# Two decoder layers on eight cores: projection units set between the tiles of the head, and each unit of a step split in two

**Trace summary.** How to read it: one execution, slowest core, us unless ns; L and a number is a source line. 1 busy time by engine, 2 the same in 40 slices (tenths; PEclk the granted TensorE clock), 3 DMA queues, 4 the chain that set the end, 5 groups by cost and what they waited for, 6 DMA issues and landing times.

```text
span 2203.9 us, 42736 instructions; the slowest of 8 cores (2189.7 to 2203.9 us)
## 1 busy us (share of the span) xinstructions
PE 1703.7 (77%) x13260; PEld 956.5 (43%) x13260; DVE 1174.0 (53%) x2097; ACT 1047.9 (48%) x2046; POOL 868.7 (39%) x1743
## 2 busy tenths in 40 slices
PE   0046778777777787777777777666999999999997
PEld 0023445445445444444454445442444444444443
DVE  1134566766756767656766666652664444444321
ACT  1253566676666666666666665652441111111111
POOL 5003445444444454345344444432233333333233
PEclk9987889888888888888988988877999999999999
DMA  4211111100000101001100000035456222222043
GB/s 91 78 58 20 21 20 21 21 1 2 2 1 2 20 2 21 2 1 21 21 1 2 1 2 2 14 65 135 139 143 111 39 39 39 39 39 39 1 153 115
DMA packets 37371, 84.96 MB, mean 39 GB/s; under 512 B 7712, under 2 KB 7968, under 8 KB 37152
## 3 DMA queue, kind: packets, MB, share of 16 engines
q0 software_dynamic: 20496, 37.82, 10.3%
q1 hardware_dynamic: 16656, 44.40, 6.2%
HBM read 103.24 MB, written 16.78 MB: 54 GB/s over the span
## 4 chain that ended last, share of the span: by engine, by line
PE 58%; issue 12%; ACT 10%; DVE 8%; POOL 4%; another core or an unknown queue 3%; DMA 2%; ACTq 0%; POOLq 0%; DVEq 0%; SPq 0%
PE psum L229 56%; DVE cacc L827 3%; ACT L559 3%; PE psum L230 2%; DVE U L827 2%; DMA AQ<-x 2%; POOL rk L1197 1%; DVE Mb L828 1%; ACT yT L559 1%; ACT yb L559 1%; ACT ex L559 1%; DMA wpost<-post_norm_w 1%; ACT X L559 1%; DVE rr L827 1%
## 5 line engine op out<-in xcount | busy, mean ns | idle before, releaser
L229 PE MATMUL psum<-h1T,hT 128*128 128x512 bf16 x2048 | 442.3, 379 | 5.0 <-DVE tmps L827 3.2
L827 DVE SCALAR_TENSOR_TENSOR cacc<-psum,gcw,cacc 128x512 f32<-128x512 f32 x384 | 286.0, 746 | 61.1 <-ACT cacc L559 49.6
L229 PEld LDWEIGHTS psum<-h1T,hT 128*128 128x128 bf16 x2048 | 200.2, 98 | 246.5 <-issue 5.3
L828 DVE TENSOR_TENSOR Mb<-psum,mask 128x512 bf16<-128x512 f32 x192 | 132.5, 690 | 258.2 <-PE psum L229 257.2
L229 PE MATMUL psum<-hT,yT 128*128 128x512 bf16 x1024 | 252.6, 393 | 13.5 <-DVE tmps L827 7.5
L559 ACT ACT_TABLE_LOAD x163 | 209.1, 1283 | 102.0 <-PE psum L229 90.6
L559 ACT ACTIVATE tmps<-psum 128x512 f32<-128x512 f32 x128 | 76.3, 597 | 358.8 <-PE psum L229 358.8
L827 DVE SCALAR_TENSOR_TENSOR U<-psum,E_l,U 128x512 bf16<-128x512 f32 x192 | 142.9, 744 | 73.5 <-PE psum L229 73.5
L559 ACT ACTIVATE cacc<-psum,gcw 128x512 f32<-128x512 f32 x128 | 87.8, 686 | 172.0 <-PE psum L229 162.7
L229 PEld LDWEIGHTS psum<-hT,yT 128*128 128x128 bf16 x1024 | 98.7, 101 | 127.4 <-issue 29.5
L828 DVE TENSOR_TENSOR sc_cu<-psum,tmps 128x512 f32<-128x512 f32 x64 | 44.3, 692 | 190.8 <-PE psum L229 186.1
(11 more groups left out here) (159 smaller groups left out, 3447.6 us busy)
## 6 DMA issues: line engine op xcount, KB each, us to landing
xr<-x SPq DMA_DIRECT2D x32, 512.0 KB, 4.2
hT<-w_sc POOLq DMA_DIRECT2D x64, 256.0 KB, 5.7
AQ<-x SPq DMA_DIRECT2D x16, 512.0 KB, 3.6
x<-xr SPq DMA_DIRECT2D x16, 512.0 KB, 5.0
out<-xr SPq DMA_DIRECT2D x16, 512.0 KB, 2.6
yT<-w_gdn POOLq DMA_DIRECT2D x16, 256.0 KB, 7.6
gw<-w_gdn POOLq DMA_DIRECT2D x16, 256.0 KB, 5.1
yT<-w_gate POOLq DMA_DIRECT2D x12, 256.0 KB, 6.3
```

What stands on the lines that cost most here:

```text
L229: mm = lambda out, l, r, start=True, stop=True: e.matmul(out, lhsT=l, rhs=r, start=start, stop=stop)
L827: stt = lambda o, a, s, b, op0, op1: e.scalar_tensor_tensor(out=o, in0=a, scalar=s, in1=b, op0=op0, op1=op1)
L828: tt = lambda o, a, b, op: e.tensor_tensor(out=o, in0=a, in1=b, op=op)
```

**Starting point.**

| what | value |
|---|---|
| time, median of 3 runs | 2216.9 us (2214.51 to 2218.12) |
| the profiled execution's time | 2205.46 us |
| its span on the slowest core | 2203.9 us |
| busy PE / DVE / ACT / POOL | 1703.7 / 1174.0 / 1047.9 / 868.7 us |
| 40 to 80 us | nothing on PE, DVE, ACT; DMA share 0.03 |
| 600 to 1000 us (steps) | PE 305.25, DVE 265.79, ACT 261.94, POOL 182.46 us busy, PE clock 0.86 |
| 1600 to 2204 us (after the steps) | PE 586.43 us busy of 604, PE clock 0.99 |
| one step, 817.9 to 855.5 us | thirteen waits of PE, 9.4 us together |

**Reference program.**

```python
h = rms_norm(x, pre_norm_w[0])
proj = h @ w_in                                   # 1024 -> 6176
qkv, z, b_logit, a_logit = split(proj, [4096, 6144, 6160])
qkv = silu(causal_depthwise_conv(qkv, conv_w))    # width 4
q, k, v = split(qkv, [1024, 2048])                # 8 heads of q and k, 16 of v
beta = sigmoid(b_logit)
g = -exp(a_log) * softplus(a_logit + dt_bias)
o = chunked_gated_delta_rule(l2(q), l2(k), v, g, beta)   # a scan over chunks
y = (rms_norm(o, norm_w) * silu(z)) @ w_out
x = x + rms_norm(y, post_norm_w[0])
```

**Change tried.**

- The head has four places for input tiles in place of two (`hx`), and SP issues the norm weight and the convolution weights after two tiles, the small gate parameters after eight tiles in place of four.
- The reciprocal root of the norm is computed on GpSimd (`norm_rstd`, a power) in place of ScalarE's root and VectorE's reciprocal; GpSimd's constants and weight loads are spread over the tiles.
- The gate logits of a tile are computed one tile later, and units 0 to 11 with their taps and SiLU stand between tiles 4 to 15; the rounds before step 0 have no units left. The barrier behind the head is gone; semaphores take its place.
- In a step each unit is two halves of four matmuls, placed in different gaps. Both `ktr(n, 1)` and `u_up(n, 6)` move to the next step's beginning, and exponents, `gg`, copies and GpSimd's work change places.

```diff
-        hx = [AQ[i][:].rearrange("p a b c -> p (a b c)").bitcast(F32) for i in range(2)]
+        hx = [AQ[i][:].rearrange("p a b c -> p (a b c)").bitcast(F32) for i in range(2)] + [
+            yfl[:, 12288 + i * 2048:14336 + i * 2048].bitcast(F32) for i in range(2)]
...
-            return u if n >= -3 and u < 8 * NW else None
+            return u if n >= 0 and u < 8 * NW else None
...
+            for t in range(NT):
+                norm_transposes(t)
+                if t > 0:
+                    gate_logits(t - 1)
+                if t >= 4:
+                    c_unit(t - 4, 0)
+                    c_unit(t - 4, 1)
+            gate_logits(NT - 1)
...
-            phase_end(e, 1)
             for n in range(-3, NSTEP + 3):
                 if 0 <= n - 1 < NSTEP:
                     ks(n - 1, 0)
+                    ktr(n - 1, 1)
                 if 0 <= n < NSTEP:
                     m_lv(n, 1)
                 if unit(n, 0) is not None:
-                    c_unit(unit(n, 0))
+                    c_unit(unit(n, 0), 0)
                 if 0 <= n < NSTEP:
                     pq_lv(n, 1)
+                if unit(n, 0) is not None:
+                    c_unit(unit(n, 0), 1)
...
                 if 0 <= n + 1 < NSTEP:
                     ee(n + 1, 0, 1)
-                    ee(n + 1, 1, 0)
...
                 if 0 <= n < NSTEP:
                     m_lv(n, 6)
+                if 0 <= n + 1 < NSTEP:
+                    ee(n + 1, 1, 0)
+                    ee(n + 1, 1, 1)
+                if 0 <= n < NSTEP:
+                    gg(n, 0)
                 if unit(n, 3) is not None:
-                    c_unit(unit(n, 3))
+                    c_unit(unit(n, 3), 0)
+                if 0 <= n < NSTEP:
+                    pq_lv(n, 6)
+                if unit(n, 3) is not None:
+                    c_unit(unit(n, 3), 1)
...
 # ScalarE
-            norm(0)
+            for t in range(NT + 2):
+                if t < NT:
+                    norm_square(t)
+                if 1 <= t <= NT:
+                    norm_copy(t - 1)
+                if 5 <= t <= 16:
+                    tap3(t - 5)
+                if t >= 6:
+                    silu(t - 6)
...
 # VectorE
-            norm(0)
+            for t in range(NT + 1):
+                if t < NT:
+                    norm_scale(t)
+                if 5 <= t <= 16:
+                    for k in range(3):
+                        tap(t - 5, k)
...
                 if 0 <= n - 2 < NSTEP:
                     yy(n - 2, 1)
+                if 0 <= n - 1 < NSTEP:
+                    u_up(n - 1, 6)
...
 # GpSimd
+            def norm_rstd(t):
+
+                e.wait_ge(S("nsq"), t + 1)
+                e.tensor_scalar(out=sd[:, t:t + 1], in0=ss[:, t:t + 1], scalar1=1.0 / D, scalar2=EPS,
+                                op0=ALU.mult, op1=ALU.add).then_inc(S("nsd0"), 1)
+                e.wait_ge(S("nsd0"), t + 1)
+                e.tensor_tensor(out=rstd[:, t:t + 1], in0=sd[:, t:t + 1], in1=mhalf[:, 0:1],
+                                op=ALU.pow).then_inc(S("nrs0"), 1)
...
+            for t in range(NT + 2):
+                if t < NT:
+                    if t == 0:
+                        put(mhalf[:], -0.5)
+                    norm_rstd(t)
+                if t < 8:
+                    weights(0, t)
+                if 9 <= t < 13:
+                    gate_weights(0, t - 9)
+                consts(t)
+                if t >= 6:
+                    carried(t - 6)
...
 # SyncE
-            e.dma_start(out=hwn, in_=pre_d[0].partition_broadcast(128)).then_inc(S("wn"), 16)
             for t in range(NT):
-                if t == 4:
+                if t == 2:
+                    e.dma_start(out=hwn, in_=pre_d[0].partition_broadcast(128)).then_inc(S("wn"), 16)
+                    e.dma_start(out=gcw[:], in_=gcw_d).then_inc(S("gcw"), 16)
+                if t == 8:
                     e.dma_start(out=gnw[:], in_=gnw_d).then_inc(S("gnw"), 16)
-                    e.dma_start(out=gcw[:], in_=gcw_d).then_inc(S("gcw"), 16)
                     e.dma_start(out=dtb, in_=bass.AP(gdtb_d.tensor, 0, [[0, 128], [0, 16], [1, 16]])).then_inc(
                         S("dtb"), 16)
                     e.dma_start(out=eA, in_=bass.AP(galog_d.tensor, 0, [[0, 128], [0, 16], [1, 16]])).then_inc(
                         S("eA"), 16)
-                if t >= 2:
-                    e.wait_ge(S("hn_ready"), t - 1)
-                    e.wait_ge(S("nsq"), t - 1)
-                e.dma_start(out=hx[t % 2], in_=x_d[t * 128:(t + 1) * 128, :]).then_inc(S(f"x{t % 2}"), 16)
+                if t >= 4:
+                    e.wait_ge(S("hn_ready"), t - 3)
+                    e.wait_ge(S("nsq"), t - 3)
+                e.dma_start(out=hx[t % 4], in_=x_d[t * 128:(t + 1) * 128, :]).then_inc(S(f"x{t % 4}"), 16)
```

More of the change, by code:

```diff
@@ L242, in c_unit, with norm_transposes, gate_logits @@
-            def c_unit(u):
+            def norm_transposes(t):
+                if t >= 2:
+                    e.wait_ge(S("ht_copied"), t - 1)
+                e.wait_ge(S("hn_ready"), t + 1)
+                for dc in range(8):
+                    i = tr(pTn[t % 2][:, dc * 128:(dc + 1) * 128], hn0[t % 2][:, dc * 128:(dc + 1) * 128])
+                i.then_inc(S("tn_done"), 1)
+            def gate_logits(t):
+                e.wait_ge(S("ht_copied"), t + 1)
+                for kc in range(8):
+                    i = mm(psum[:, LM, t * 32:(t + 1) * 32], hT[:, kc, t * 128:(t + 1) * 128], wbg[:, kc, :],
+                           kc == 0, kc == 7)
+                if t == NT - 1:
+                    i.then_inc(S("bg_done"), 1)
@@ L243, in c_unit @@
+            def c_unit(u, hf):
                 w, i = divmod(u, 8)
                 nb, g = w % 4, w // 4
-                b = take(e, ("c", u))
-                e.wait_ge(S(f"gw{i}"), 16 * (g + 1))
-                for kc in range(8):
-                    m = mm(pbank(b), gwt[g][:, i, kc, :], hT[:, kc, nb * 512:(nb + 1) * 512], kc == 0, kc == 7)
-                m.then_inc(S("c_mm"), 1)
-            def z_unit(n, c):
-                b = take(e, ("z", n, c))
+                if hf == 0:
+                    take(e, ("c", u))
+                    if w < 4:
+                        e.wait_ge(S("ht_copied"), 4 * (w + 1))
+                    e.wait_ge(S(f"gw{i}"), 16 * (g + 1))
+                b = GB["c", u][0]
+                for kc in range(4 * hf, 4 * hf + 4):
+                    m = mm(pbank(b), gwt[g][:, i, kc, :], hT[:, kc, nb * 512:(nb + 1) * 512], kc == 0, kc == 7)
+                if hf == 1:
+                    m.then_inc(S("c_mm"), 1)
@@ L253, in z_unit @@
+            def z_unit(n, c, hf):
+                if hf == 0:
+                    take(e, ("z", n, c))
+                b = GB["z", n, c][0]
                 t0 = tok(n, c)
-                for p in range(4):
+                for p in range(2 * hf, 2 * hf + 2):
                     e.wait_ge(S(f"wz{p}"), 16 * (grp(n) + 1))
@@ L422, in pe_program @@
                 if unit(n, 0) is not None:
-                    c_unit(unit(n, 0))
+                    c_unit(unit(n, 0), 0)
                 if 0 <= n < NSTEP:
                     pq_lv(n, 1)
+                if unit(n, 0) is not None:
+                    c_unit(unit(n, 0), 1)
+                if 0 <= n - 2 < NSTEP:
+                    ytr(n - 2, 1)
                 if (n) % 2 == 0 and 0 <= n // 2 + 1 < NW:
                     css_one(n // 2 + 1, 0)
-                if 0 <= n - 2 < NSTEP:
-                    ytr(n - 2, 1)
                 if unit(n, 1) is not None:
-                    c_unit(unit(n, 1))
+                    c_unit(unit(n, 1), 0)
                 if 0 <= n < NSTEP:
                     m_lv(n, 2)
+                if unit(n, 1) is not None:
+                    c_unit(unit(n, 1), 1)
                 if 0 <= n - 1 < NSTEP:
                     vv(n - 1, 0)
+                if (n) % 2 == 0 and 0 <= n // 2 + 1 < NW:
+                    css_one(n // 2 + 1, 1)
                 if 0 <= n < NSTEP:
@@ L439, in pe_program @@
                     oo(n - 1, 0)
-                if (n) % 2 == 0 and 0 <= n // 2 + 1 < NW:
-                    css_one(n // 2 + 1, 1)
+                if unit(n, 2) is not None:
+                    c_unit(unit(n, 2), 0)
                 if 0 <= n < NSTEP:
                     m_lv(n, 3)
-                if unit(n, 2) is not None:
-                    c_unit(unit(n, 2))
                 if (n) % 2 == 0 and 0 <= n // 2 + 1 < NW:
@@ L449, in pe_program @@
                     pq_lv(n, 3)
+                if unit(n, 2) is not None:
+                    c_unit(unit(n, 2), 1)
                 if (n) % 2 == 0 and 0 <= n // 2 + 1 < NW:
@@ L716, in act_program @@
                     x_up(n, 1)
+                if 0 <= n - 1 < NSTEP:
+                    vcopy(n - 1, 0)
+                if 0 <= n - 2 < NSTEP:
+                    ycopy(n - 2, 1)
                 if unit(n, 1) is not None:
                     tap3(unit(n, 1))
```

(82 more changed lines are left out.)

177 lines of the change are left out of this document (60 added, 117 removed).

**Forecast.** It took waits to bound the touched stretches: broadcasts and units run alone in the head, TensorE's waits for VectorE and ScalarE in the steps. 2216.9 - 33 (head) - 28 (steps) = 2156 us, range 2110 to 2192 us.

**Effect.** New time over old: 1.033, so slower.

The changed kernel takes 2283.8 us (median of 4 runs, 2282.24 to 2291.15) against 2217.5 us of the kernel before in the same comparison: ratio 1.033, 95% interval 1.030 to 1.037. It is 66 us slower.

A forecast was written before the change was run, and what follows sets the result against it.

The forecast's parts named there:

- The head: Stretch before step 0: step 0 ready near 173 us in place of 206.82 us, 33 us gained.
- the pause behind the two broadcasts: Head, waiting on dt_bias and A_log: stays about as long (64.73 us), starts some 10 us later, over at about 103 us.
- the twelve projection units that no longer run alone behind the gate chain: Head: the 55.8 us stretch of twelve units alone goes, since all twelve lie between the tiles.
- The squares, columns, rows and masks of step 0: End of the head, after the gate chain's 12 us: this work of step 0 takes some 15 us.
- The middle of a step: The 32 steps: about 0.9 us of 9.4 us of TensorE waits comes back in each, 28 us.
- the units cut in two halves: TensorE in a step: halves of 0.95 us cover both a masking (0.7 to 1.0 us) and the update after it.
- The exponent tiles moved before the last masking feed ScalarE earlier: Late in a step: exponent tiles come earlier to ScalarE, part of the 0.9 us a step; TensorE waited 1.18 us there.
- The way to the other side: Steps: reordered in-order queues make new waits, 1.5 us a step, 48 us, more than the head gives: 2232 us; slower 0.06.
- VectorE's last U update behind the next step's first work: VectorE's queue between steps: one named source of the new waits of 1.5 us a step; slower 0.06.
- the second half of a unit behind a masking: In-order queues within a step: the other named source of the new waits of 1.5 us a step; slower 0.06.

**Why the prediction was wrong.**

It forecast 2156 us, from 33 us gained in the head and 28 us in the steps; measured were 2283.8 us. The side was wrong: the head gained nearly what was forecast, and the steps lost 94.7 us.

**The head: the gain came, part of its sum by luck.** It said that the pause behind the two broadcasts would keep its length and only start later, and that the gain lies in the twelve projection units that no longer run alone behind the gate chain: 33 us. The first copy into X, which opens step 0, came 29.7 us earlier on the mean of eight cores, and with the new head alone on the old steps the kernel took 2194.4 us, ratio 0.988 (0.983 to 0.992). Two terms missed and cancelled. The pause became shorter (49.8 us in place of 64.73 us on the core compared) and ended at 90.3 us there, where about 103 us was forecast. The squares, columns, rows and masks of step 0 behind the gate chain took 27 us (145.0 to 172.1 us), where some 15 us was forecast.

**The middle of a step: the size came, its cause is shown in part.** It gave 0.9 us a step to the units cut in two halves and to earlier exponents. The stretch from level 1 to level 6 went from 25.82 to 24.29 us; one exponent tile of some 0.66 us (842.58 to 843.24 us in the trace before) had left that stretch, which leaves about 0.9 us. TensorE's waits in the places that the halves were to cover did fall, over 220 to 1440 us of core 2: for the masked tiles from 58.2 to 43.6 us, for U between the levels from 38.9 to 8.9 us. But the SiLU of unit 1 had left this stretch too, and with it back in the middle, there ahead of unit 2's tap, the stretch took 27.4 to 27.5 us, more than before the change. The halves alone were not run.

**The step that failed: "The exponent tiles moved before the last masking feed ScalarE earlier".** They didn't. Tile (1,0) moved from ahead of level 6 to behind it. Tile (1,1) did come earlier on TensorE, 0.9 in place of 3.75 us behind level 6, but ScalarE ran it later, 9.5 in place of 4.95 us behind. Two exponent tiles and a tile of decays (gg) now stand in front of projection unit 3 and of pq_lv(6), the products of the last level. They share three PSUM banks with the unit, so TensorE, which works its queue in order, waits for ScalarE's exponents and copy before it may begin the unit. The unit's second half came 6.9 us behind level 6 in the step shown, where the whole unit had come 0.23 us behind it. The convolution taps of this unit stand ahead of the next step's products and U on VectorE, and ahead of the last exponent on ScalarE; VectorE idled 6.9 us for them (0.90 us before), and the next step's first matmul, which puts U into X, waited up to 3.4 us for U. Level 6 to that matmul took 13.83 us, not 9.25.

**The main cause, shown from both sides: TensorE's new order behind level 6.** It has both exponent tiles and the first gg ahead of unit 3, and the unit cut around the last level's products (pq_lv(6)). With only this order put on the old steps and the new head, and ScalarE's tap of unit 3 moved back as it needs, the kernel took 2259.4 us, 65 us more than the 2194.4 us without it, and its steps 76.3 us more, of the 94.3 us that the whole new step costs. With only this order taken out of the changed kernel, it took 2226.2 us, 58 us less, and the steps gave back 48 us; with VectorE's last tap of unit 3 ahead of the last product as well, 2200.0 us, 84 us less, 82 us of them in the steps. The unit behind pq_lv(6) and a gg by itself, in the kernel before, doesn't make the loss (2221.6 us, ratio 1.003), nor does the SiLU with two table loads between the exponents (put back: 2294.6 us, no gain). Which of the tiles moved ahead of the unit costs most was not run. These kernels ran on different chips, on which the kernel before took 2208.9 to 2217.5 us; the ratios to it say the same (0.988 and 1.021; 1.033, 1.007 and 0.993).

**The way to the other side that it named** was of the right kind: new waits of in-order queues, at 1.5 us a step and 2232 us. They were 3.1 us a step net (43.46 against 40.32), and the places named, VectorE's last U update behind the next step's first work and the second half of a unit behind a masking, carry little of it: with the moved U update and the halves of the other units left as they are, and the two queues above put back, the step took 40.56 us. It had a chance of 0.06. TensorE's waits at the end of the step were read as time to be won (1.18 us behind an exponent). That wait was already one for a bank of the ring, which a tile put in front of a unit makes longer for the unit.

What stays open are 12 us in the steps between the kernel of 2200.0 us (steps 1271.5 us) and the new head with the old steps (1259.2 us). Two kernels that differ in the place of unit 1's SiLU alone put 1.31 us a step of its longer end down to that SiLU between the exponents (10.71 against 9.40 us), and the same place saves 2.87 us in the middle; what else of the new step costs the difference was not split. The pause in the head ended on all eight cores, before and after, within 1.4 to 6.3 us of the second broadcast's landing, and on four cores of a further execution with the new head, where that came at 73 to 75 us, it ended at 75 to 77 us; but no run took the broadcasts away.

**What to carry to other kernels.**

Before moving work ahead of a unit in an in-order queue, follow what else stands behind that unit on the other engines, and count the buffers of the ring that the moved work takes: a filler that needs a buffer waits for whoever empties it. Look for the stretch of the step that releases the next one and keep its feeder early; here the middle won 1.5 us and this stretch lost 4.6 us. And repair in the queue that caused the delay: the same unit's taps moved later on two other engines took 2.7 us off that stretch and gave 1.9 and 0.6 us back elsewhere.

**What the runs showed of the hardware.**

- Two broadcasts of 128 KB in pieces of 64 bytes held up one queue's next tile while the DMA engines of core 2 were almost idle (3 GB/s between 40 and 80 us before the change). ScalarE's idle time in this pause was 56.5 to 65.5 us on the eight cores before, 49.9 to 54.8 us with the broadcasts behind eight tiles in place of four, and from 35.4 to 69.9 us in further executions of kernels with the new head, each time up to shortly behind the second landing. The Trainium skill, "DMA: Bandwidth & Descriptors", section "Two DMAs through the same engine are not ordered", says that within one queue of one DMA engine descriptors start in order; that the tile comes only behind them agrees with that.
- The granted clock that the profile gives for an idle head is to be checked against the pace of the matmuls. Before the change it reads 1.00 on core 2 in every stretch up to 135 us, but each group of eight transposes there took 1.01 us. In the changed kernel such a group took 1.01 us where the clock reads 0.50, the level of 1.2 GHz (94.13 us, core 2), and 0.61 us where it reads 1.00 (98.10 us). So the transposes of the head before the change went at the pace of the lower level. With it the mean clock over the span (0.898 to 0.910 before, 0.861 to 0.886 after) says little of the steps, where it was 0.86 and 0.85.
